# The point in the transfer order at which the fifth and later x tiles are asked for

## The edit

SyncE's wait ahead of the request for tile 4 is for both transfers of the key weights (semaphore k at 32), where it was for the first half of the query weights (semaphore q at 16). The requests of later tiles stand behind it in the same queue. Nothing else differs.

```diff
             for n in range(18):
                 if n == 4:
-                    e.wait_ge(s_win["q"], 16)
+                    e.wait_ge(s_win["k"], 32)
                 x_in(n)
```

## The program it belongs to

```python
mod = jax.nn.silu(c) @ w_ada[l] + b_ada[l]
shift1, scale1, gate1, shift2, scale2, gate2 = [m[:, None, :] for m in jnp.split(mod, N_MOD, axis=-1)]

h = _rmsnorm(x, norm1_w[l]) * (1.0 + scale1) + shift1
z = h @ w_in[l] + b_in[l]
q, k, v, u, g_a, g_b = jnp.split(z, split_pts, axis=-1)
q = _rmsnorm(q.reshape(b, s, N_NA_HEADS, HEAD_DIM), q_norm_w[l])
k = _rmsnorm(k.reshape(b, s, N_NA_HEADS, HEAD_DIM), k_norm_w[l])
...
y_na = _neighbourhood_attention(q, k, v, rpb[l]) @ w_na_out[l]
y_fn = _fourier_mix(u) @ w_fn_out[l] + b_fn_out[l]
merged = jax.nn.sigmoid(g_a) * y_na + jax.nn.sigmoid(g_b) * y_fn
x = x + gate1 * (merged @ w_o[l])

h2 = _rmsnorm(x, norm2_w[l]) * (1.0 + scale2) + shift2
x = x + gate2 * (jnp.square(jax.nn.relu(h2 @ w_mlp_in[l])) @ w_mlp_out[l])
```

## Where the time went without the edit

| | |
|---|---|
| time, median of 3 (lowest to highest) | 1084.67 us (1081.58 to 1088.94) |
| the profiled execution: time, span of its slowest core (6) | 1082.89 us, 1081.3 us |
| spans of the 8 cores | 1071.6 to 1081.3 us |
| TensorE, VectorE, ScalarE, GpSimd busy | 89%, 44%, 36%, 20% |
| x tile, median from issue to landing, all 50 | 6.8 us |

### Profiler output for the unedited kernel

How to read it: one execution, slowest core, us unless ns; L and a number is a source line. 1 busy time by engine, 2 the same in 40 slices (tenths; PEclk the granted TensorE clock), 3 DMA queues, 4 the chain that set the end, 5 groups by cost and what they waited for, 6 DMA issues and landing times.

```text
span 1081.3 us, 17071 instructions; the slowest of 8 cores (1071.6 to 1081.3 us)
## 1 busy us (share of the span) xinstructions
PE 962.4 (89%) x5931; PEld 484.5 (45%) x6032; DVE 477.1 (44%) x862; ACT 394.1 (36%) x640; POOL 212.3 (20%) x166
## 2 busy tenths in 40 slices
PE   0458888779888769999999999999999999999998
PEld 0224434445555644444444454444444444444443
DVE  1236455546666671222224655344344344344343
ACT  3064587547665662222226661111111111111110
POOL 3013213300000012434424355010601060000000
PEclk9989899989999689999999999999999999999999
DMA  9985534776665567011007965031402230000113
GB/s 181 151 166 119 105 118 109 117 145 159 130 115 152 153 127 128 20 40 39 28 13 178 291 152 158 1 45 34 128 29 31 48 117 1 1 1 10 69 78 156
DMA packets 61347, 103.90 MB, mean 96 GB/s; under 512 B 4304, under 2 KB 40272, under 8 KB 61264
## 3 DMA queue, kind: packets, MB, share of 16 engines
q0 software_dynamic: 31856, 32.25, 21.8%
q1 hardware_dynamic: 29408, 70.56, 19.8%
HBM read 122.45 MB, written 12.58 MB: 125 GB/s over the span
## 4 chain that ended last, share of the span: by engine, by line
PE 74%; DMA 9%; ACT 6%; issue 5%; DVE 4%; POOL 1%; another core or an unknown queue 0%; SPq 0%; ACTq 0%; DVEq 0%; POOLq 0%
PE ps_all L626 20%; PE ps_all L642 20%; PE ps_all L568 5%; PE ps_all L570 5%; DMA arena<-x 5%; PE ps_all L498 4%; DMA arena<-w_in 4%; PE ps_all L604 4%; PE ps_all L576 3%; PE ps_all L573 3%; PE ps_all L418 2%; ACT arena L716 2%; PE ps_all L459 2%; ACT arena L660 1%; ACT arena L702 1%
## 5 line engine op out<-in xcount | busy, mean ns | idle before, releaser
L626 PE MATMUL ps_all<-arena 128*128 128x512 bf16 x1004 | 222.4, 379 | 1.1
L642 PE MATMUL ps_all<-arena 128*128 128x512 bf16 x1003 | 222.2, 379 | 1.1
L786 ACT ACTIVATE arena<-ps_all 128x512 f32<-128x512 f32 x128 | 76.3, 597 | 336.1 <-PE ps_all L626 334.4
L642 PEld LDWEIGHTS ps_all<-arena 128*128 128x128 bf16 x1024 | 100.3, 98 | 120.7
L626 PEld LDWEIGHTS ps_all<-arena 128*128 128x128 bf16 x1024 | 100.0, 98 | 120.5
L1030 DVE SCALAR_TENSOR_TENSOR arena<-ps_all,arena 128x512 bf16<-128x512 f32 x128 | 88.4, 692 | 139.9 <-ACT arena L786 139.9
L1046 DVE TENSOR_TENSOR arena<-ps_all,arena 128x512 f32<-128x512 f32 x128 | 88.6, 692 | 121.3 <-PE ps_all L642 121.3
L1130 POOL TENSOR_TENSOR arena<-arena 128x1024 bf16<-128x1024 f32 x32 | 75.3, 2362 | 118.0 <-PE ps_all L642 73.6
L716 ACT ACTIVATE arena<-ps_all 128x1280 bf16<-128x1280 f32 (+1 forms) x64 | 77.4, 1210 | 48.2 <-PE ps_all L459 43.5
L418 PE MATMUL ps_all<-arena 128*128 128x512 bf16 (+1 forms) x279 | 69.4, 395 | 11.5 <-DVE arena L849 7.7
L995 DVE TENSOR_TENSOR arena<-ps_all,arena 128x512 f32<-128x512 f32 x32 | 22.1, 692 | 127.6 <-ACT arena L760 127.6
(11 more groups left out here) (111 smaller groups left out, 1046.2 us busy)
## 6 DMA issues: line engine op xcount, KB each, us to landing
arena<-x SPq DMA_DIRECT2D x50, 512.0 KB, 6.8
arena<-w SPq DMA_DIRECT2D x32, 512.0 KB, 4.0
arena<-w_ada POOLq DMA_DIRECT2D x12, 1024.0 KB, 11.7
arena<-w POOLq DMA_DIRECT2D x32, 256.0 KB, 10.7
out<-arena SPq DMA_DIRECT2D x16, 512.0 KB, 2.7
arena<-w_in POOLq DMA_DIRECT2D x14, 512.0 KB, 24.4
scr_rows<-arena SPq DMA_DIRECT2D x32, 128.0 KB, 3.2
arena<-scr_rows SPq DMA_DIRECT2D x16, 256.0 KB, 2.9
```

The lines of the kernel that those rows point to most:

```text
L626: ins = e.matmul(bank(n % 4), lhsT=W1q[qt % 2][:, kc, fc * 128:(fc + 1) * 128], rhs=h2T[:, kc, tb * 512:(tb + 1) * 512], start=(kc == 0), ...
L642: ins = e.matmul(bank(4 + n % 4), lhsT=aTq[i % 2][:, fc, tl * 128:(tl + 1) * 128], rhs=W2q[qt % 2][:, fc, hc], start=(fc == 0), stop=(fc = ...
L786: e.activation(out=sqf[n % 2], in_=bank(n % 4), func=AF.Square).then_inc(s_sqf)
```

## Timing with the edit

Run time went up by 0.88%.

The changed kernel took 1093.21 us (median of 6 runs, 1092.77 to 1093.86) against 1083.52 us of the kernel before, measured beside it. The ratio is 1.0088 with a 95% interval of 1.0067 to 1.0109: 9.7 us slower, within 1%, and almost twice the 5.4 us that the sum had given.

The account below looks back on a forecast made before the run. The kernel was taken to wait for data, with ScalarE held by the fifth x tile: 8.5 us later arrival, of which 5.4 us stays after ScalarE's 3.10 us idle time, giving likeliest 1090.0 us, range 1085.5 to 1096.0.

Parts of the forecast that it names:

- the sum: Tile 4 arrives 8.5 us later (67.5 for 59.0); ScalarE goes on at 73.6 in place of 68.23, 5.4 us later.
- ScalarE, and TensorE behind it, is held by the fifth tile (n = 4): At the fourth query step TensorE needs ScalarE's squares, which stand behind tile n = 4's square; tile landed 12.68 us after request.
- the key weights land sooner without the x tiles beside them: Three x tiles (1.57 MB, some 4.5 us) leave the stretch; key weights land near 60 in place of 64.3.
- tile 4 then takes 7.5 us and lands at 67.5 us: Requested behind the key weights, sharing engines with the value weights: 7.5 us, arrival at 67.5 in place of 59.0.
- some 3 us of this come back: ScalarE's 3.10 us idle for the first key block goes, since that block now waits for no weights.
- everything behind hangs on this progress, transfers too, so I expect the delay to stay: After the first key block, ScalarE's 5.4 us delay is expected to stay to the kernel's end.
- its rivals: Chain slack further on, or key weights at 57 and tile in 5 us: end within 1 us, 1084.5; no separate chance.

## Looking back

### Why the prediction was right in direction and short in size

The main cause of the 9.7 us, by which the time rose from 1083.52 to 1093.21 us, is that the fifth and sixth x tiles were asked for 12.6 us later (58.3 in place of 45.7 us, mean of the cores), on a stretch where ScalarE's program needs tile 4 ahead of the first squared query block and tile 5 ahead of the second, and TensorE waits behind it. It costs in two parts of about the same size: the late tiles themselves, and a second collision that they bring about, of tile 7 with the transposed Fourier weights. With the change kept and only the Fourier weights asked for later, so that tile 7 went ahead of them, the kernel was 0.41% slower than before in place of 0.88%; the same edit on the kernel before moved nothing that could be measured (ratio 1.0013, interval 0.9984 to 1.0042).

The prediction's sum was: tile 4 lands 8.5 us later, 3.1 us of that come back where ScalarE had stood idle, and the remaining 5.4 us stay to the end. Its likeliest time was 1090.0 us, in a range of 1085.5 to 1096.0.

- That ScalarE, and TensorE behind it, is held by the fifth tile (n = 4) was right. With tiles 4 and 5 asked for as before and only the seventh and later tiles held back, nothing was lost (ratio 0.9974). In the kernel before, the key weights held the first key block a little longer still, to 64.26 us; in that run, where they had less beside them, it started at 61.36 (core 6).
- That the key weights land sooner without the x tiles beside them, near 60 in place of 64.3 us, was right: the request that waits for them went out at 58.3 us in the mean of the cores, 58.84 on core 6.
- That tile 4 then takes 7.5 us and lands at 67.5 us was a little too late: its square starts at 65.05 on core 6, 6.0 us later than before and not 8.5 (57.2 to 65.1 us in the mean of the cores, close to the sum).
- That some 3 us of this come back, because ScalarE had stood idle for the first key block, was right: on core 6 that block's square is 3.15 us late where tile 4's is 6.0, in the mean 4.6 late where tile 4's is 7.8.
- The step that failed is "everything behind hangs on this progress, transfers too, so I expect the delay to stay". The delay grew. Two transfers hang on two different events: tile 7's request on the scaling of tile 4, which moved by 6 us, and the Fourier weights' request on the fourth projection, which moved by 3.1 us. Their order changed (66.7 ahead of 68.33 became 72.77 behind 71.46), tile 7 took 10.66 us in place of about 4, ScalarE waited 7.24 us for it, and the delay was 10.5 us (all on core 6). Without this collision the kernel with the changed request was 4.5 us slower, close to the 5.4 us of the sum. That 1093.21 us still lies inside the range is luck so far as this half goes: the prediction named nothing that could make the delay grow, and its rivals were all ways for it to shrink.
- That a collision makes a loss by itself was shown apart from the change: with the Fourier weights asked for one projection earlier in the kernel before, tile 7's square waited 2.6 us in the mean and the kernel took 1087.23 against 1084.30 us.

The second wait also lowers TensorE's clock, but on core 6 the time lost by that is gone at the next step. TensorE was idle from 77.9 to 86.0 us on core 6, and the windows of the changed kernel (us; window length, busy time of PE, PEld, DVE, ACT and POOL; PEclk as a part of full speed, DMA share, GB/s) show the granted clock at the lower of its two levels, 0.50 of full speed, on its return. The first projection then takes 2.95 us, where one at full speed takes 1.89:

```profile
82.00:84.00 2.00, 0.00 (x0) 0.00 (x0) 0.00 (x0) 0.49 (x1) 0.00 (x0) 0.62 0.80 245
84.00:86.00 2.00, 0.04 (x1) 0.07 (x1) 0.00 (x0) 1.91 (x5) 0.00 (x0) 0.50 0.04 12
86.00:88.00 2.00, 2.00 (x11) 1.29 (x12) 1.35 (x2) 1.82 (x5) 0.41 (x1) 0.50 0.00 0
```

But TensorE's next transposes, which need the scaling of tiles 6 and 7, start 10.5 us later than in the kernel before, no more than tile 7's square does. In the kernel before TensorE had waited 1.60 us there for VectorE's scaling; the changed kernel has no such wait, and the slow stretch falls into that place (before, then after):

```profile
81.57 0.61 PE L376 MATMUL ps_all<-arena 128*128 128x128 bf16 x8 [1.60 <-DVE arena L810]
```

```profile
92.07 0.61 PE L376 MATMUL ps_all<-arena 128*128 128x128 bf16 x8
```

The late tiles' own part was not measured by itself: it is what was left, 4.5 us, when the collision was taken out. The mean delay rose further, from 9.9 us at the scaling of tiles 6 and 7 to 11.4 us at the last scaling near 320 us, and the mean span of the cores is 11.3 us longer, in one profiled execution each. So the delay stays from there to the end, as the prediction had it; why it rose by 1.5 us was not followed.

### What to carry to other kernels

When a request is moved, list every transfer whose trigger it shifts, and by how much each: two transfers that hang on different events shift by different amounts, and the order between them may turn over. A tile that an in-order engine squares ahead of other work is needed at that place in the program, however deep its buffers; look for the first consumer before giving its request a later turn. Where some tiles have slack and others have none, hold back only those with slack: with tiles 4 and 5 left in place and the rest held, this kernel lost nothing (ratio 0.9974, interval 0.9959 to 0.9988).

### What the runs showed of the hardware that was not expected

A transfer of x that is asked for while casting transfers of the other queue are outstanding can stand almost still at first. In the changed kernel, the queue of tile 7, asked for at 72.77 us, had 5.6% of the engines' time and 0.12 MB from 73 to 79 us, against 73.5% for the casting queue, and then 49.5% against 44.2% from 79 to 84 us. Lost turns are not all of it: neither of the two queues moved a packet from 72.77 to 74.3 us, and the first of x came behind 77.3. In the kernel before, where tile 7 was asked for ahead of the Fourier weights, at 66.73, its first packets came by 67.8. The kernel before shows the same after its three x tiles were asked for at 46.28 us; its DMA rows from 46 to 50.5 us and from 50.5 to 56 us (packets whose times overlap count in full, so a share can pass 100%):

```profile
q0 software_dynamic: 784, 0.62, 118.8%
q1 hardware_dynamic: 3, 0.01, 0.7%
```

```profile
q0 software_dynamic: 381, 0.37, 56.5%
q1 hardware_dynamic: 237, 0.89, 48.7%
```

The Trainium skill, in "DMA: Bandwidth & Descriptors", section "Queues, rings and completion order", says that each DMA engine takes turns between the queues that have work for it, a packet at a time. The second stretch of each pair agrees with that (49.5% against 44.2%, 48.7% against 56.5%). The first stretch does not look so, and no run here shows how far the x queue had no work for the engines yet and how far it did not get its turns. It is not so at every request: tile 4's, at 58.84 us in the changed kernel with the value weights still coming in, found its first packets by 61 us (39.5% against 35.1% from 60.5 to 61 us). For the time it means that being 1.3 us behind a casting transfer of 1 MB (72.77 against 71.46) cost tile 7 over 6 us (10.66 against 4.1).
